# Three single-use weight slots in a mixture-of-experts kernel: in an expert's output buffer and in the residual's buffer

### What is the reference?

```python
h = h + concat(lru_out, att_out) @ w_out
xt = rmsnorm(h, norm2_g)                       # 256 tokens x 2048 (meta tokens are dropped)
gate = ...                                     # top-1 of 4 groups, then top-2 of its 4 experts
y = zeros_like(xt)
for e in range(16):
    he = silu(xt @ w_gate[e]) * (xt @ w_up[e]) # 2048 -> 512
    y = y + gate[:, e:e+1] * (he @ w_down[e])  # 512 -> 2048
h = h + y
out = rmsnorm(h, final_norm_g)
```

### What was edited?

Three slots (14, 15, 16) are added and used once each, for the loads 10, 15 and 16. Slot 14 lies where `y_hi` and `y_lo` will lie; slots 15 and 16 lie in `h_res`. All other loads ("RINGED") go through the 14 slots of the ring as before. Loads 15 and 16 wait until `hn_lo` is whole, since their slots overwrite the residual. The first addition of expert output (expert 0, in unit 1) therefore takes its residual from `hn_hi` and writes `h_res` anew, in two instructions of 512 columns for each step; `hn_lo` is added afterwards in a pass of its own (`add_rest`). That addition has to wait until loads 15 and 16 have been used (j = 4, 5 of unit 1), so in unit 1 the combine products stand after j = 6 and j = 7, before the turn, and behind it. The units beyond 16 use semaphores of two loads each.

```diff
--- before.py
+++ after.py
@@ -36,6 +36,7 @@
 PAIRS = 12
 HID_PAIRS = KC // 2
 SLOTS = 14
+ONCE = (10, 15, 16)
 PW = 2 * F
 FLUSH = 4
 A, B = NE - 2, NE - 1
@@ -175,7 +176,7 @@
             return got
 
 
-        h_res, _, _ = place("h_res", [P, NT, D], F32)
+        h_res, H_AT, _ = place("h_res", [P, NT, D], F32)
 
         mix_hi, MIX, _ = place("mix_hi", [P, KC, TX], F32R)
         mix_lo, _, MIX_END = place("mix_lo", [P, KC, TX], F32R)
@@ -223,7 +224,8 @@
         x_t, _, X_END = place("x_t", [P, 4, 4, 4, C], F32, MIX)
         slot_at = [WREG + SLOT_BYTES * n for n in range(WREG_SLOTS)]
         slot_at += [STAGE + RING_BYTES, STAGE + RING_BYTES + SLOT_BYTES, STAGE + 2 * RING_BYTES,
-                    STAGE, STAGE + SLOT_BYTES, X_END, X_END + SLOT_BYTES]
+                    STAGE, STAGE + SLOT_BYTES, X_END, X_END + SLOT_BYTES,
+                    STAGE + 2 * RING_BYTES + SLOT_BYTES, H_AT, H_AT + SLOT_BYTES]
         w_slot = [place(f"w_slot{n}", [P, 2, PW], F32, at)[0] for n, at in enumerate(slot_at)]
         y_hi, _, Y_LO = place("y_hi", [P, 2, F], F32R, STAGE + 2 * RING_BYTES + SLOT_BYTES)
         y_lo = place("y_lo", [P, 2, F], F32R, Y_LO)[0]
@@ -288,8 +290,8 @@
         misc_in = sem("misc_in")
         gates_in = [sem(f"gates_in{i}") for i in range(2)]
         raw_in = [sem(f"raw_in{i}") for i in range(RING)]
-        slot_in = [sem(f"slot_in{i}") for i in range(SLOTS)]
-        extra_in = [sem(f"extra_in{i}") for i in range(PAIRS)]
+        slot_in = [sem(f"slot_in{i}") for i in range(SLOTS + len(ONCE))]
+        extra_in = [sem(f"extra_in{i}") for i in range(PAIRS // 2)]
         fgain_in, out_done = sem("fgain_in"), sem("out_done")
         carried = sem("carried")
         consts_ready, dve_step, pool_step = sem("consts_ready"), sem("dve_step"), sem("pool_step")
@@ -315,6 +317,7 @@
         block_done, h_ready, h_turned, h_t_ready, logits_done = (
             sem("block_done"), sem("h_ready"), sem("h_turned"), sem("h_t_ready"), sem("logits_done"))
         h_sq = sem("h_sq")
+        h_whole = sem("h_whole")
         h_ms, h_rstd, rstd_listed = sem("h_ms"), sem("h_rstd"), sem("rstd_listed")
         hn_hi_ready, hn_lo_ready = sem("hn_hi_ready"), sem("hn_lo_ready")
         rt_max, rt_exp = sem("rt_max"), sem("rt_exp")
@@ -354,9 +357,19 @@
         def first(h):
             return isinstance(h, int) and h < 2
 
+        RINGED = [n for n in range(len(LOADS)) if n not in ONCE]
+
+        def slot_of(n):
+
+            return SLOTS + ONCE.index(n) if n in ONCE else RINGED.index(n) % SLOTS
+
         def landed(n):
 
-            return 16 * (n // SLOTS + 1)
+            return 16 if n in ONCE else 16 * (RINGED.index(n) // SLOTS + 1)
+
+        def before(n):
+
+            return RINGED[RINGED.index(n) - SLOTS] if n not in ONCE and RINGED.index(n) >= SLOTS else -1
 
         def h_part(t, i):
 
@@ -479,9 +492,9 @@
 
             def load_static(n):
 
-                at_least(eng, S.pair_used, n - SLOTS + 1)
+                at_least(eng, S.pair_used, before(n) + 1)
                 _, e, j = LOADS[n]
-                load_pair(e, j, n % SLOTS, slot_in[n % SLOTS])
+                load_pair(e, j, slot_of(n), slot_in[slot_of(n)])
 
             for q in range(OUT_RING + 2):
                 load_out(q)
@@ -491,11 +504,13 @@
                 load_out(q)
                 if q - OUT_RING - 2 < WREG_SLOTS:
                     load_static(q - OUT_RING - 2)
-            for n, freed in ((7, N_OUT - 2), (9, N_OUT - 1), (10, N_OUT)):
+            for n, end, freed in ((7, 9, N_OUT - 2), (9, 11, N_OUT - 1), (11, 15, N_OUT)):
                 eng.wait_ge(chunk_done, OUT0 + freed)
-                for m in range(n, {7: 9, 9: 10, 10: SLOTS}[n]):
+                for m in range(n, end):
                     load_static(m)
-            for n in range(SLOTS, X_AT):
+            eng.wait_ge(hn_lo_ready, NT * BLOCKS)
+            eng.wait_ge(members, 1)
+            for n in range(15, X_AT):
                 load_static(n)
             eng.wait_ge(tab_ready, 1)
             units = eng.value_load(tab_i[0:1, N_TAB:N_TAB + 1], min_val=NE, max_val=NE + MORE)
@@ -506,7 +521,7 @@
                         e = eng.value_load(tab_i[0:1, ds(k - NE, 1)], min_val=0, max_val=NE - 1)
                         eng.wait_ge(extra_go, k - NE + 1)
                         for j in range(PAIRS):
-                            load_pair(e, j, j, extra_in[j])
+                            load_pair(e, j, j, extra_in[j // 2])
                         eng.wait_ge(X.pair_used, PAIRS * (k - NE + 1))
                         apart(eng)
             for n in range(X_AT, A * PAIRS):
@@ -1228,6 +1243,29 @@
                 return eng.scalar_tensor_tensor(out=h, in0=ps[:, bank:bank + 2, :], scalar=gates[:, t, ds(e, 1)],
                                                 in1=h, op0=ALU.mult, op1=ALU.add).then_inc(U.added, 1)
 
+            def parts(a, t, i):
+
+                return a[:, t, :, :].rearrange("p c (a b q) -> p a b q c", a=2, b=2)[:, :, i, :, :]
+
+            def add_first(step):
+
+                t, i = step // 2, step % 2
+                eng.wait_ge(S.combined, step + 1)
+                for a in range(2):
+                    h = h_part(t, i)[:, a, :].rearrange("p (q c) -> p q c", c=KC)
+                    ins = eng.scalar_tensor_tensor(out=h, in0=ps[:, 5 + a, :].rearrange("p (q c) -> p q c", c=KC),
+                                                   scalar=gates[:, t, 0:1], in1=parts(hn_hi, t, i)[:, a, :, :].bitcast(F32),
+                                                   op0=ALU.mult, op1=ALU.add)
+                ins.then_inc(S.added, 1)
+
+            def add_rest():
+
+                eng.wait_ge(S.added, 4)
+                for t in range(NT):
+                    h = h_res[:, t, :].rearrange("p (q c) -> p c q", c=KC)
+                    eng.tensor_tensor(h, h, hn_lo[:, t, :, :].bitcast(F32), ALU.add).then_inc(h_whole, 1)
+                eng.wait_ge(h_whole, NT)
+
             def swiglu(U, k, bank, h_f=h_f):
 
                 eng.wait_ge(U.th_ready, k + 1)
@@ -1311,8 +1349,13 @@
                     list_out(S, g + 1, tok[:, (g + 1) % 2, :, :])
                 if k > 0:
                     y_low(S, k - 1)
+                    if k == 1:
+                        eng.wait_ge(S.pair_used, max(ONCE) + 2)
                     for step_n in range(4):
-                        add(S, k - 1, step_n, k - 1, step_n // 2, step_n % 2)
+                        if k == 1:
+                            add_first(step_n)
+                        else:
+                            add(S, k - 1, step_n, k - 1, step_n // 2, step_n % 2)
                 if k == FLUSH:
                     units = eng.value_load(tab_i[0:1, N_TAB:N_TAB + 1], min_val=NE, max_val=NE + MORE)
                     with eng.If(units > NE):
@@ -1333,6 +1376,8 @@
                                 eng.sem_inc(extra_go, 1)
                 turn_back_list(S, k, g, tok[:, g % 2, u, 0:1])
                 swiglu(S, k, 2)
+                if k == 1:
+                    add_rest()
                 if u == QUAD - 1 and g + 2 < QUADS:
                     eng.wait_ge(S.x_gathered, GROUPS * (g + 2))
                     select_quad(g + 2)
@@ -1725,9 +1770,6 @@
                     eng.wait_ge(U.added, 4 * k + step)
                 sums(step // 2, step % 2, 5).then_inc(U.combined, 1)
 
-            def arrived(n):
-                eng.wait_ge(slot_in[n % SLOTS], landed(n))
-
             def extras():
                 with eng.Fori(NE, NE + MORE) as kx:
                     with eng.If(units > kx):
@@ -1737,15 +1779,13 @@
                         gather_extra(i)
                         eng.wait_ge(X.x_ready, KC * (i + 1))
                         for j in range(HID_PAIRS):
-                            eng.wait_ge(extra_in[j], 16 * (i + 1))
-                            if j % 2 == 0:
-                                eng.wait_ge(extra_in[j + 1], 16 * (i + 1))
+                            eng.wait_ge(extra_in[j // 2], 2 * 16 * (i + 1))
                             hidden(X, lambda kc: x_at(1, kc, 0), 2, j, (j - j % 2, j - j % 2 + 1))
                         turn(X, i, 1)
                         eng.wait_ge(X.h_ready, i + 1)
                         for f in range(FC):
                             j = HID_PAIRS + f
-                            eng.wait_ge(extra_in[j], 16 * (i + 1))
+                            eng.wait_ge(extra_in[j // 2], 2 * 16 * (i + 1))
                             down(X, f, j)
                         for step_n in range(4):
                             combine(X, i, step_n)
@@ -1773,9 +1813,10 @@
                     if j % 2 == 0:
                         arrived(n)
                         arrived(n + 1)
-                    hidden(S, lambda kc: x_at(g, kc, u), 0, j, (n % SLOTS, (n + 1) % SLOTS))
-                    if k > 0 and j in (2, 3, 5, 6):
-                        combine(S, k - 1, (2, 3, 5, 6).index(j))
```

(20 more changed lines are left out.)

### What did one profiled run look like?

How to read it: one execution, slowest core, us unless ns; L and a number is a source line. 1 busy time by engine, 2 the same in 40 slices (tenths; PEclk the granted TensorE clock), 3 DMA queues, 4 the chain that set the end, 5 groups by cost and what they waited for, 6 DMA issues and landing times.

```text
span 889.1 us, 12410 instructions
## 1 busy us (share of the span) xinstructions
PE 843.2 (95%) x5013; PEld 557.9 (63%) x5013; DVE 401.1 (45%) x602; ACT 277.0 (31%) x447; POOL 46.4 (5%) x81
## 2 busy tenths in 40 slices
PE   7999999998999999999999999999999999898983
PEld 7999999998999988887543444434444333233331
DVE  6965555565887755546132222322223212321216
ACT  6444444445777744442210111101111011001103
POOL 4000000001322400000000000000000000000000
PEclk9999999998999999999999999999999999999997
DMA  9555555574666378656899999999999999999992
GB/s 252 150 143 142 142 145 144 149 185 125 181 169 179 125 291 341 236 203 273 337 401 422 422 420 421 419 421 421 422 421 422 420 422 421 421 421 421 422 403 110
DMA packets 127216, 266.42 MB, mean 300 GB/s; under 512 B 9555, under 2 KB 93620, under 8 KB 102324
## 3 DMA queue, kind: packets, MB, share of 16 engines
q1 hardware_dynamic: 126994, 265.76, 79.7%
q10 hardware_dynamic: 178, 0.05, 0.0%
HBM read 263.69 MB, written 2.10 MB: 299 GB/s over the span
## 4 chain that ended last, share of the span: by engine, by line
PE 75%; DMA 20%; DVE 3%; ACT 1%; issue 0%; POOL 0%; SPq 0%; DVEq 0%; ACTq 0%
PE ps L1688 18%; DMA w_slot<-in_exp_w_up 15%; PE ps L1401 9%; PE ps L1406 9%; PE ps L1402 9%; PE ps L1705 8%; PE ps L1579 7%; PE ps L1586 3%; PE ps L1715 3%; DMA w_slot<-in_exp_w_down 3%; PE ps L1661 2%; DMA raw<-in_w_in 2%; PE ps L1482 1%; PE ps L1384 1%; PE ps L1651 1%; PE ps L1480 1%
## 5 line engine op out<-in xcount | busy, mean ns | idle before, releaser
L1688 PE MATMUL ps<-w_slot,x_t 128*64 128x512 f32 x1024 | 240.3, 600 | 12.0 <-DMA w_slot<-in_exp_w_up 11.9
L1401 PE MATMUL ps<-xt_hi,w_hi 128*128 128x272 f32 (+1 forms) x640 | 165.2, 292 | 2.7 <-DVE xt_lo L914 2.7
L1688 PEld LDWEIGHTS ps<-w_slot,x_t 128*64 128x64 f32 x1024 | 77.0, 136 | 138.2 <-issue 137.5
L1402 PE MATMUL ps<-xt_lo,w_hi 128*128 128x272 f32 (+1 forms) x640 | 161.1, 286 | 0.0
L901 DVE TENSOR_TENSOR w_lo<-raw,w_hi 128x2048 fp32r<-128x2048 f32 x56 | 127.8, 2286 | 43.4 <-ACT w_hi L644 43.4
L1228 DVE SCALAR_TENSOR_TENSOR h_res<-ps,gates,h_res 128x1024 f32<-128x1024 f32 x64 | 81.8, 1283 | 143.1 <-PE ps L1715 143.1
L644 ACT ACTIVATE w_hi<-raw 128x2048 fp32r<-128x2048 f32 x56 | 107.2, 1919 | 91.1 <-DMA raw<-in_w_in 52.1
L1401 PEld LDWEIGHTS ps<-xt_hi,w_hi 128*128 128x128 f32 x640 | 121.5, 190 | 6.6 <-issue 4.0
L1705 PE MATMUL ps<-w_slot,h_f 128*64 128x512 f32 x504 | 113.4, 597 | 9.0 <-DVE h_f L1237 8.1
L1402 PEld LDWEIGHTS ps<-xt_lo,w_hi 128*128 128x128 f32 x640 | 121.5, 190 | 0.3
L826 ACT ACTIVATE gu_sb<-ps,tok 128x512 f32<-128x512 f32 x16 | 11.0, 690 | 250.3 <-PE ps L1688 250.3
(11 more groups left out here) (244 smaller groups left out, 775.3 us busy)
## 6 DMA issues: line engine op xcount, KB each, us to landing
w_slot<-in_exp_w_gate SPq DMA_DIRECT2D x64, 1024.0 KB, 21.9
w_slot<-in_exp_w_up SPq DMA_DIRECT2D x64, 1024.0 KB, 23.4
w_slot<-in_exp_w_down SPq DMA_DIRECT2D x64, 1024.0 KB, 23.5
raw<-in_w_in SPq DMA_DIRECT2D x40, 1024.0 KB, 5.7
raw<-in_w_out SPq DMA_DIRECT2D x16, 1024.0 KB, 5.0
h_res<-in_x SPq DMA_DIRECT2D x2, 1024.0 KB, 6.8
out<-yout SPq DMA_DIRECT2D x4, 512.0 KB, 3.9
g_w<-in_gate_a_w SPq DMA_DIRECT2D x8, 64.0 KB, 1.9
```

Of the source, the lines that this page charges most:

```text
L1401: eng.matmul(o, w_hi[s][:, k, :], act_hi[:, k, t0:], start=(k == 0), stop=False, skip_group_check=True)
L1402: eng.matmul(o, w_hi[s][:, k, :], act_lo[:, k, t0:], start=False, stop=False, skip_group_check=True)
L1688: ins = eng.matmul(ps[side * C:(side + 1) * C, bank, :], x(2 * j + c), w_slot[slots[side]][:, half, c * F:(c + 1) * F], start=(j + c == 0) ...
```

### How fast was the old version?

| | us |
|---|---|
| median time, 3 runs | 889.48 |
| the profiled execution: time | 890.67 |
| the profiled execution: span | 889.1 |
| PE busy | 843.2 (95%) |
| DVE busy | 401.1 (45%) |
| ACT busy | 277.0 (31%) |
| mean DMA rate | 300 GB/s |
| share of the chain that ended last: PE / DMA / DVE | 75% / 20% / 3% |

### Did it help?

The kernel now needs 0.54% more time.

| | us |
|---|---|
| kernel before, median of 4 runs | 889.68 |
| changed kernel, median of 4 runs | 895.07 (893.63 to 895.98) |
| ratio, changed to before | 1.0054 (95% interval 1.0038 to 1.0070) |
| changed kernel, profiled execution: time | 895.28 |
| changed kernel, profiled execution: span | 893.4 |

What follows compares the result with a forecast made beforehand. The prediction took the weight stream as the limit, saturated from about 460 us and waiting for slots before. It added 2.5 us, from a loss of 3.0 at most or 0.6, to 889.5: 892.0 us, range 888.0 to 894.5.

Steps and rivals of the forecast that it cites:

- The single-use slots bring a lead that can't outlive their use: Weight stream: slots are used once; from load 31 on, each load again waits for the pair fourteen ring places back.
- its cap of 1.7 loads or 4 us: Weight stream: most the lead can grow before it runs dry and waits for load 34; 32.2 of 34 loads landed.
- A step of the first addition takes 2.1 us: Expert 0's addition in unit 1: two strided 512 halves a step; four steps with 0.7 us products end at 470.2 us.
- The residual pass hides behind the down products: Later residual pass, 8 us, was to hide behind the down products.
- Down product f = 0 ends at 473.3 us: Expert 1's first down product, before at about 468.2 us; load 34 about 2.2 us later, at 475.5, against 472.5: 3.0 lost at most.
- the sum: Whole kernel: 889.5 plus 2.5 us gives 892.0 us.
- The working: Load 34's delay: 3.0 us lost at most, 0.6 if the strided steps take 1.4 us.
- The strongest way to the other side: Unit 1: additions hide, down comes at its old time, stream keeps about 2 us: 887.5 us; faster by over 0.3% had 0.09.

Runs made afterwards that it cites:

- the reordered kernel: Changed kernel with expert 0's third and fourth additions behind expert 1's down products and the residual pass one unit later: 888.39 us, ratio 0.9981 to the kernel before.

### Why was the prediction right in its direction and too small in its size?

The cause of the measured loss is where the first additions stand, and there their length. Expert 0's output is added to the residual in four steps that lie in series before expert 1's down products, and the next weight loads wait for slots that those down products free; load 34 is the first of them, and it waits for the first quarter of expert 1's down products (f = 0). In the changed kernel it was issued at 474.6 us, where that quarter ended at about 468.2 us before, and the stream of weights stood empty in between. With the changed additions alone, and none of the new slots, the kernel took 895.03 us, 1.0053 of the kernel before; the whole change took 895.07 us, 1.0054 of it. With all three slots and all additions kept, but two of the four steps moved behind down products of expert 1 and the residual pass moved one expert later, it took 888.39 us, 0.19% below the kernel before.

The forecast was 892.0 us in a range of 888.0 to 894.5. The measured median of 895.07 us lies 0.6 us above that range; the ratio of 1.0054, taken of the 889.48 us that the forecast started from, gives 894.3, just inside. The direction was forecast weakly: 0.45 for slower by over 0.3%, 0.46 for within 0.3%.

Point by point:

- **The single-use slots bring a lead that can't outlive their use.** Right, with its cap of 1.7 loads or 4 us: the stream was 2.5 MB (5.9 us) ahead at 460 us, and of that (424 - 323) x 8 = 0.8 MB were gone by 468 us, which leaves 1.7 MB, 4.0 us. By 500 us it was 2.2 MB behind, where the kernel with the changed additions and no new slots stood too (336 and 335 GB/s over 395 to 500 us). In the reordered kernel 0.9 MB of the lead survived. One slot alone, with the old additions, gained 0.17% (0.07 to 0.27%), no less than the three slots in the reordered kernel.
- **A step of the first addition takes 2.1 us, and four in series push the down products of expert 1 to 471.4 us.** Right: 2.08 to 2.12 us a step, down products at 470.87 us, where the kernel before had them at 466.46. Each half reads `hn_hi` with a distance between neighbouring elements and took 1.09 us for 512 columns; the plain addition took 1.28 us for 1024. The Trainium skill, "Vector Engine (DVE) Microarchitecture Reference", section 5.2, lists 1.73 ns a column where one source hops 4 KiB at every element, against 1.05 for contiguous streams, plus about 75 ns an instruction. An estimate from that page is 0.96 us for 512 columns; the trace, where the hop is 512 bytes and the other source is PSUM, has 1.09. The measurement decides.
- **The residual pass hides behind the down products.** Right for the changed kernel: 7.4 us from 470.7 us on, done before expert 1's down products ended (479.9 us) and `y_hi` and `y_lo` were made of them. In a kernel with the last two addition steps behind down products the pass started 3.4 us later, at 474.08 us, and that showed how little room it had: `y_lo` of expert 1 waited for it until 481.45 us, loads stopped for 10.1 us, and the kernel took 893.64 us.
- **Down product f = 0 ends at 473.3 us, so the stream restarts at 475.5 and loses 3.0 us at most; the sum is 2.5 us.** This is the term that was mis-sized: 5.4 us were lost, and load 34 was issued at 474.6 us, 1.3 us after that forecast, although the down products started 0.5 us before theirs. Two things were missing in the term, and its working has two weak places.
  - *The clock.* The sum took the down product f = 0 at its old 1.8 us; 3.7 us passed from its start to the issue of load 34. In the changed kernel TensorE was busy for 2.77 of the 5 us from 465 us on, between waits for the additions, and the granted clock fell to 0.50 of full speed, 1.2 instead of 2.4 GHz, from 468 to about 474.8 us. All four down products took 9.04 instead of 7.14 us. With small products in TensorE's waits, the clock stayed at 1.00, the down products took 7.14 us again and the kernel 892.43 us, about 2.6 us less; the ratios to the kernel before are 1.0054 (1.0038 to 1.0070) without and 1.0026 (1.0013 to 1.0039) with them, so the share is shown but roughly sized (1.6 us by the traces, which puts load 34 that much earlier after unit 1 is reached). The Trainium skill, "TensorE: Matmul & The Clock Gate", Part 1, says that the clock has these two levels and falls when the engine hasn't been busy of late; the trace agrees.
  - *The refill.* The sum let the stream run at its full 421 GB/s once restarted. It moved 374 GB/s from 478 to 488 us, which is 0.47 MB, or 1.1 us. The windows show this; no run isolates it, and its cause is open. With the small products in the waits the ten microseconds from 475.3 us on, as far behind the issue of load 34, ran at 404 GB/s.
  - *The working.* It gives 3.0 us at most and 0.6 with steps of 1.4 us instead of 2.1; four such steps save 2.8 us, so the lower end is 0.2. The 2.5 us of the sum lie between the two with no reason given for the place.
- **The strongest way to the other side, 887.5 us with the additions hidden and the down products on time.** It wasn't what this kernel did, but it is close to what the reordered kernel did (888.39 us, down products from 465.1 us on), though with two of the four additions moved away.

What stays open is how much of the loss is the length of the additions and how much their late place: plain additions in the new places were not tried. An estimate from the rows: four steps of 1.28 us instead of 2.11 would end 3.3 us earlier, which is most of the 4.4 us by which the down products were late. Nor is it settled why one slot alone gains 1.5 us, where its windows show a lead of 0.3 MB, 0.7 us, at 500 us.

### What carries over to other kernels?

A buffer that is used once moves the stream forward only until the ring's first reuse; ask which release the stream waits for next, and whether the edit that frees the buffer delays that release. Here a lead of 5.9 us was bought with a delay of about 6 us at the one product that gave the next slot back (the next load at 474.6 us instead of about 468.2). When work must be delayed to make room, put it behind the products that free slots, and check the engine's next deadline: the same 7.4 us pass was free in one place, and 3.4 us later it stopped the loads for 10.1 us and cost the whole gain.

### What did the runs show of the hardware?

- Before the granted clock fell to 0.50 at about 468 us, TensorE had been busy for 4.95 of the 8 us from 460 us on (0.93 to 1.59 us in each 2 us), and its longest wait between two products was 1.6 us. With small products put into these waits (9.3 us busy of the 10 from 458 us on) the clock stayed at 1.00, and so it did in the reordered kernel (7.03 us busy of the same 8).
- An addition of 512 columns that reads `hn_hi` at a distance of 512 bytes took 1.09 us, 2.1 ns a column; the plain one of 1024 columns took 1.28 us, 1.25 ns a column. The pass over 2048 columns, which reads and writes `h_res` at every 16th element and reads `hn_lo` contiguously, took 3.75 us, 1.83 ns a column.
- After the hole the stream took some time to be back at 421 GB/s: the changed kernel moved 374 GB/s from 478 to 488 us, and 425 in the twelve microseconds after that. The reordered kernel, whose loads were also issued one at a time there, moved 368 and 379 GB/s from 468 to 478 and from 478 to 488 us. Whether a short queue is the reason was not tested.
